# Split expert weights: buffers counted free at the last group of products, and eight experts written out without a loop

### Which function is being tuned?

```python
D_MODEL, SEQ, N_EXPERTS, TOP_K, D_FF_EXPERT = 1024, 256, 8, 2, 3584

def moe_swiglu(h, router, e_gate, e_up, e_down):
    logits = (h @ router).astype(jnp.float32)
    top_vals, top_idx = lax.top_k(logits, TOP_K)
    gates = jax.nn.softmax(top_vals, axis=-1)
    combine = jnp.sum(jax.nn.one_hot(top_idx, N_EXPERTS, dtype=jnp.float32) * gates[..., None],
                      axis=-2).astype(h.dtype)
    y = jnp.zeros_like(h)
    for e in range(N_EXPERTS):
        y = y + combine[..., e:e + 1] * swiglu(h, e_gate[e], e_up[e], e_down[e])
    return y
```

### What does the change do?

PE raises `split_used` at the first product of a unit's third group in place of the first product of its first group, and the count begins at three in place of two. Since products end in order, ACT may then overwrite `w_hi` of a unit once its two groups with high weights have ended. DVE gets a wait of its own on the same count, one higher, so that `w_lo` of unit u + 2 is written once the third group of unit u has begun. Where the first round is built, all eight experts are written out one after the other, with constants in their waits and addresses. A later round, which runs only if an expert has over 128 tokens, keeps its loop.

```diff
         def all_experts(engine, r, expert):
 
-            base = 0 if r is None else r * (NE // 2)
+            if r is None:
+                for e in range(NE):
+                    expert(r, e // 2, e % 2, e, e == NE - 1)
+                return
+            base = r * (NE // 2)
             expert(r, base, 0, 0, False)
             with engine.Fori(0, NE // 2 - 1) as i:
                 for q in (1, 2):
-                    expert(r, (i if r is None else base + i) + q // 2, q % 2, i * 2 + q, False)
+                    expert(r, base + i + q // 2, q % 2, i * 2 + q, False)
             expert(r, base + (NE // 2 - 1), 1, NE - 1, True)
...
                 dve.wait_ge(hi_ready, passed(pair, q, u + 1, 2 * NT))
+                dve.wait_ge(split_used, passed(pair, q, u + 2, 2 * NT))
                 dve.tensor_tensor(split_view(w_lo, u), unit_view(s, u), split_view(w_hi, u).bitcast(F32),
                                   ALU.subtract).then_inc(lo_ready, 1)
...
-            pe.matmul(ps[2][:, 96:96 + NE], ones[:, :], S3(8)[:, 0, :], start=True, stop=False).then_inc(split_used, SPLITS - 1)
+            pe.matmul(ps[2][:, 96:96 + NE], ones[:, :], S3(8)[:, 0, :], start=True, stop=False).then_inc(split_used, SPLITS)
...
                         for kk, k in enumerate(ks):
-                            last = pe.matmul(o, x_hi[:, k, :], w[0][:, kk, :], start=(k == 0), stop=False)
-                            if kk == 0:
-                                last.then_inc(split_used, 1)
+                            pe.matmul(o, x_hi[:, k, :], w[0][:, kk, :], start=(k == 0), stop=False)
...
                         for kk, k in enumerate(ks):
                             last = pe.matmul(o, x_hi[:, k, :], w[1][:, kk, :], start=False, stop=(k == KD - 1))
+                            if kk == 0:
+                                last.then_inc(split_used, 1)
...
-                                    if n == 0 and kk == 0 and half == 0:
+                                    if n == 2 and kk == 0 and half == 0:
                                         last.then_inc(split_used, 1)
```

### What does the profiler show before the change?

The page is one execution under the profiler, slowest core; times in us unless marked ns, Lnnn a source line. Parts: engine busy times, 40 slices in busy tenths (PEclk is TensorE's granted clock), DMA queues, the critical chain, the costliest instruction groups (busy, mean ns, idle before and its releaser), DMA issues.

```text
span 1455.4 us, 18942 instructions
## 1 busy us (share of the span) xinstructions
PE 1418.8 (97%) x7384; PEld 1200.4 (82%) x7384; DVE 1143.9 (79%) x955; ACT 949.4 (65%) x840; POOL 70.4 (5%) x96
## 2 busy tenths in 40 slices
PE   7999999999998999999999999999999999999997
PEld 6978999988887788888888878888878888888885
DVE  5885545445756888888888888888888889889996
ACT  4435443434554677877877777787777777778774
POOL 5000000003001200000000000000000000001300
PEclk9999999999999999999999999999999999999999
DMA  8621555558633899999999999999999999999990
GB/s 267 223 68 59 171 176 174 187 182 316 242 116 149 316 410 403 380 406 363 377 388 378 383 357 377 389 367 391 374 356 387 384 377 380 379 387 360 409 352 31
DMA packets 156768, 443.57 MB, mean 305 GB/s; under 512 B 7840, under 2 KB 44920, under 8 KB 156680
## 3 DMA queue, kind: packets, MB, share of 16 engines
q1 hardware_dynamic: 152040, 425.47, 77.2%
q0 software_dynamic: 4496, 16.32, 3.0%
q10 hardware_dynamic: 144, 0.52, 0.1%
HBM read 427.02 MB, written 15.27 MB: 304 GB/s over the span
## 4 chain that ended last, share of the span: by engine, by line
PE 93%; DVE 3%; ACT 1%; SPq 1%; issue 1%; DMA 1%; POOL 0%; POOLq 0%; DVEq 0%; ACTq 0%
PE bank L1932 21%; PE bank L1914 14%; PE bank L1908 14%; PE bank L1917 14%; PE bank L1579 7%; PE bank L1581 7%; PE bank L1580 7%; PE bank L1944 2%; PE bank L1508 1%; DMA ring<-in_l_w_in_dram 1%; PE bank L1661 1%; ACT l_w L767 1%; PE bank L1690 1%; SPq L563 0%; DVE l_w L1059 0%
## 5 line engine op out<-in xcount | busy, mean ns | idle before, releaser
L1365 DVE TENSOR_TENSOR w_lo<-ring,w_hi 128x2048 fp32r<-128x2048 f32 x336 | 768.1, 2291 | 108.8 <-ACT w_hi L941 108.5
L941 ACT ACTIVATE w_hi<-ring 128x2048 fp32r<-128x2048 f32 x336 | 644.2, 1918 | 139.4 <-PE bank L1908 92.1
L1908 PE MATMUL bank<-w_hi,x_hi 128*128 128x512 f32 x896 | 244.9, 395 | 2.5 <-issue 2.5
L1914 PE MATMUL bank<-w_hi,x_lo 128*128 128x512 f32 x896 | 240.2, 390 | 0.4 <-DVE x_lo L1423 0.4
L1917 PE MATMUL bank<-w_lo,x_hi 128*128 128x512 f32 x896 | 239.9, 390 | 0.0
L1059 DVE TENSOR_TENSOR l_w<-ring,l_w 128x2048 fp32r<-128x2048 f32 x62 | 142.2, 2294 | 115.6 <-ACT l_w L767 115.4
L1914 PEld LDWEIGHTS bank<-w_hi,x_lo 128*128 128x128 f32 x896 | 168.2, 188 | 36.6 <-DVE x_lo L1423 0.9
L1917 PEld LDWEIGHTS bank<-w_lo,x_hi 128*128 128x128 f32 x896 | 168.3, 188 | 35.4
L1908 PEld LDWEIGHTS bank<-w_hi,x_hi 128*128 128x128 f32 x896 | 164.4, 188 | 34.4 <-issue 3.3
L767 ACT ACTIVATE l_w<-ring 128x2048 fp32r<-128x2048 f32 x62 | 118.5, 1913 | 68.6 <-PE bank L1579 54.5
L1579 PE MATMUL bank<-n_hi,l_w 128*128 128x256 f32 x544 | 152.9, 281 | 3.3 <-DVE n_lo L1051 1.8
(11 more groups left out here) (310 smaller groups left out, 1269.2 us busy)
## 6 DMA issues: line engine op xcount, KB each, us to landing
ring<-in_l_e_gate_dram SPq DMA_DIRECT2D x56, 2048.0 KB, 10.3
ring<-in_l_e_up_dram SPq DMA_DIRECT2D x56, 2048.0 KB, 10.7
ring<-in_l_e_down_dram SPq DMA_DIRECT2D x56, 2048.0 KB, 10.9
ring<-in_l_w_in_dram SPq DMA_DIRECT2D x12, 1024.0 KB, 8.1
ring<-in_l_w_gate_dram SPq DMA_DIRECT2D x11, 1024.0 KB, 5.2
ring<-in_l_w_up_dram SPq DMA_DIRECT2D x11, 1024.0 KB, 8.0
ring<-in_l_w_in_dram SPq DMA_DIRECT2D x5, 2048.0 KB, 10.1
ring<-in_l_w_down_dram SPq DMA_DIRECT2D x5, 2048.0 KB, 7.7
```

What stands on the lines that cost most here:

```text
L941: act.activation(split_view(w_hi, u), unit_view(s, u), ACT.Copy).then_inc(hi_ready, 1)
L1365: dve.tensor_tensor(split_view(w_lo, u), unit_view(s, u), split_view(w_hi, u).bitcast(F32), ALU.subtract).then_inc(lo_ready, 1)
L1908: last = pe.matmul(o, x_hi[:, k, :], w[0][:, kk, :], start=(k == 0), stop=False)
L1914: pe.matmul(o, x_lo[:, k, :], w[0][:, kk, :], start=False, stop=False)
```

### What were the times without the change?

| | |
|---|---|
| time, median of 3 (lowest to highest) | 1456.84 us (1456.33 to 1457.54) |
| the profiled execution: its time, its span | 1457.09 us, 1455.4 us |
| PE busy | 1418.8 us, 97% of the span |
| DVE busy | 1143.9 us, 79% |
| ACT busy | 949.4 us, 65% |
| busy in the stretch 560 to 680 us: PE, DVE, ACT | 120.00, 105.73, 91.50 of 120.00 us |
| DMA share in that stretch | 0.99 |
| the chain that ended last: PE, DVE, ACT, issue | 93%, 3%, 1%, 1% |

### Faster or slower?

Change in run time: -0.31%.

| | before | after |
|---|---|---|
| median of 17 runs (lowest to highest) | 1458.13 us (1456.33 to 1463.73) | 1454.3 us (1452.86 to 1455.27) |
| ratio to before, 95% interval | | 0.9969 (0.9962 to 0.9977) |
| the profiled execution: span | 1455.4 us | 1453.5 us |

The kernel became faster by 0.31%, about 4.5 us. The ratio compares undisturbed runs and is not the quotient of the two medians, which lie 3.8 us apart.

What follows compares the result with a forecast made beforehand. TensorE was taken to bound the kernel where the change acts. Removed jumps (3.1 us) plus last transposes (0.8 us) gave 3.9 us, from 1456.84 to about 1453.0 us, range 1451.0 to 1455.2.

Steps and rivals of the forecast that it cites:

- two jumps: Loop passes of the experts: writing them out removes two jumps back of TensorE, 1.53 us each, 3.1 us saved.
- TensorE bounds the expert stage: Expert stage: TensorE runs without a pause at 2.72 us a unit; neither ScalarE nor VectorE holds a product back.
- the earlier free of the buffers: High weight buffers in the expert stage: freeing them one group of four, 0.91 us, earlier only widens slack.
- the rival: Written-out experts: straight-line code stalls TensorE's sequencer once per expert, 1.25 us each, ending near 1464 us; chance of slower 0.06.
- the last transposes of each expert: Load before each expert's last transposes waits 0.26 us; 0.1 us of it gained, eight times, about 0.8 us.
- the new wait of VectorE: VectorE's subtract: the gate opens near 1012.13, before ScalarE's release at 1012.30, so never later; VectorE gains about 0.15 us.
- the transposes of the second hidden tile of each pair: Second transpose of each pair: ScalarE's copy there follows its own eviction, not TensorE, so nothing moves.
- the predicted 3.9 us: Whole kernel: total gain, 3.1 us from the jumps plus 0.8 us from the last transposes.
- the second term: Last transposes of the eight experts: their share of the forecast gain, about 0.8 us.

### Why was the prediction right, and which term was off?

The main cause is TensorE's jump back at the end of a loop pass. The prediction put two jumps at 3.1 us, read from experts with and without one between them. With TensorE alone written out, and nothing else changed, seven experts took 833.14 us in place of 836.15 us, 3.01 us less, and the kernel ran at 0.998 (0.997 to 0.9989) of the time before; with every engine but TensorE written out, both pauses stayed (1.76 and 1.03 us) and nothing was gained, 1.0006 (0.9996 to 1.0016). So the pause is TensorE's own and no wait for the engines that feed it.

That TensorE bounds the expert stage, and that the earlier free of the buffers with the high halves of the weights only widens slack, held: ScalarE's idle time ahead of the copies that fill them went from 139.4 to 80.2 us by a count that lets it start earlier, and a unit of weights still took TensorE 2.72 us.

That straight-line code would stall TensorE as a jump does was the rival, at 1464 us. It did not come about: with all eight experts written out no issue gap is left between them, and neighbours are 118.92 to 118.98 us apart.

The term that was mis-sized is the last transposes of each expert, the four products with which TensorE turns the expert's last hidden tile. It was put at 0.1 us each, 0.8 us in all. Against the kernel before they gained 1.32 - 1.27 = 0.05 us in each of the six middle experts, 0.12 us in the first and 0.01 us in the last, 0.4 us in all: the wait of their weight load, 0.26 us before, went away, but it had cost the products only these 0.05 us. A step that failed is that writing out the other engines was given no price. With all experts written out and the buffers freed as before, these transposes took 1.38 us, and with all engines but TensorE written out as well; with TensorE alone written out they stayed at 1.32. So writing out the other engines cost 0.06 us and the early free took 0.11 us back. The cost fits ScalarE's copies. With the loop they start 0.42 to 0.43 us after the start of the group of products that raises their count. Written out, those that also have a wait for a transfer start after 0.48 to 0.49 us, and those without one still after 0.42 to 0.43; in the trace the former have the wait for TensorE's count on a semaphore instruction of its own, which in the loop stands on the copy.

That the new wait of VectorE is never later than what it waits for already was right of the events and wrong of the instruction. With the loop kept, the early free alone made the kernel slower, 1.0017 (1.0008 to 1.0026): where VectorE's subtract, which makes the low half of the weights, waited for ScalarE's copy, it started 0.12 us after the copy in place of 0.03 us before, and the transposes of the second hidden tile of each pair went from 1.43 to 1.50 us. Written out, with constants in both waits, it starts 0.03 us after, and those transposes stay at 1.43 us, as the prediction said. The two halves of the change therefore do not add: the early free cost about 1.0 us in seven experts with the loop (837.19 against 836.15 us) and gained about 1.0 us without it (832.66 against 833.69 us).

Seven experts account for 3.49 us of the gain, 2.99 us of it at the jumps and 0.44 us at the last transposes. The interval of the ratio stands for 3.4 to 5.5 us, so the rest may be nothing; a further gain outside these experts was not shown. That the predicted 3.9 us comes so near the 3.8 us between the two medians is in part luck, as the second term was half of what it was put at. The time itself came out 1.3 us above the 1453.0 us forecast, as the kernel before measured 1458.13 us in these runs and the prediction started from 1456.84.

### What carries over to other kernels?

Where one engine is busy without a pause, look at how long its own branch takes and read the price of a jump as the difference between passes with and without one; write out that engine first. Here TensorE alone, written out, gave most of the gain, and the other engines' jumps were too short to matter. A wait that is always met early can still delay the instruction it is added to, when it moves the wait that is met last onto an instruction ahead. Buffers freed earlier were worth what the one waiting reader on the bounding engine gains, here 0.05 us in most experts, whatever the idle time of the engines that fill them.

### What did the runs show of the hardware?

TensorE's jump back left it idle for 0.90 to 1.76 us, eight times in the four kernels that kept its loop, and the branch itself took 3.31 to 4.26 us. In each of the eight, the trace has one 16 KB transfer of the queue q8, of the kind "instruction", that begins 1.0 to 1.4 us after the start of the branch; the branch ends 1.2 to 1.4 us after the transfer, and the longest branch (4.26 us) has the longest transfer (1.85 us). This fits instructions of the loop's start being read again. No run kept the jump and took the transfer away, so the cause inside the jump stays argued and not shown.

The Trainium skill, Advanced Engine Details and Errata, section Control Flow Timing, gives about 108 ns for a compare-and-branch. In the kernel before, TensorE's branch that leaves the loop (0.08 us) and ScalarE's and VectorE's branches (0.04 to 0.07 us) stay below it; for TensorE's two jumps back, at 3.70 us each, the trace does not agree, and the measurement decides.

Where a wait stands matters. VectorE's subtract started 0.03 us after the end of ScalarE's copy with that wait on the subtract itself, 0.10 us after it with the wait on a semaphore instruction ahead, and 0.12 us after it with the wait on a register operation ahead. After the start of TensorE's group it was 0.43 us with the wait on the subtract and 0.50 us with the wait on a semaphore instruction.
